# Up projection of a gated MLP in unsplit float32 on column tiles, with the part buffers given to the weight stream

### Which function is being tuned?

```python
def conv_glu_ffn(x, w_up, conv_w, conv_b, w_down):
    u = x @ w_up                                   # 1024 -> 2 * 2816
    u = lax.conv_general_dilated(u, conv_w, window_strides=(1,), padding=((CONV_WIDTH - 1, 0),), ...,
                                 feature_group_count=2 * D_FF) + conv_b      # causal, width 3
    g, val = jnp.split(u, 2, axis=-1)
    return (jax.nn.gelu(g) * val) @ w_down

x = layer_norm(ALPHA * x + mix, ln1_g[l], ln1_b[l])                          # self attention
x = layer_norm(ALPHA * x + memory_cross_attention(x, mem, w_mq[l], w_mkv[l], w_mo[l]), ln2_g[l], ln2_b[l])
x = layer_norm(ALPHA * x + conv_glu_ffn(x, w_up[l], conv_w[l], conv_b[l], w_down[l]), ln3_g[l], ln3_b[l])
```

### What does the change do?

- The up strips are no longer split. Own tokens (64 columns of x1) run as float32 matmuls in two column halves of the array, 256 gate and value columns each. The two front tokens run after them, at the group's end, in four quarter tiles (half of the columns by even or odd k), into one bank that is zeroed once.
- The 128 x 256 sums of own tokens are turned by two transposes; the front tokens are brought to the same banks by two small matmuls with a picking matrix that adds even and odd k. Both now come behind the next group's up matmuls, and the last turn comes one down unit later.
- Part buffers go from eight pairs to six. The two pairs freed become four slots of the stream after the scores, and the twelve buffers of the six pairs become slots once their last strip of mo is used. Up slots are free at the end of their group.
- The float32 x1 is used directly: the high and low copies of it for this stage go away. Several semaphores are merged.

```diff
 def is_native(kind, n):
-    return kind == "down" or kind == "mq"
+    return kind in ("mq", "up", "down")

-LATE_PARTS = 8
-EARLY_SCORED = 11
+SCORED_EXTRA = 4
+PART_EXTRA = 2 * SCORED_PARTS

 def released_at(u):
+    if UNITS[u][0] == "up":
+        return UNIT_AT["up", UNITS[u][1] // 4 * 4 + 3]
...
-    return SPLIT_UNITS[max(n - (PARTS if n < N_EARLY else LATE_PARTS), 0)]
+    return SPLIT_UNITS[max(n - (PARTS if n < N_EARLY else SCORED_PARTS), 0)]

         if UNITS[u] == LATE_AFTER:
-            free += [(UNIT_AT["mv", 3], RING + EXTRA + n, -2) for n in range(LATE_EXTRA)]
+            free += [(UNIT_AT["mv", 3], FIRST_LATE + n, -2) for n in range(LATE_EXTRA)]
+            free += [(SPLIT_UNITS[LAST_USE[part_of_slot(n)]], n, -4) for n in range(FIRST_PART, N_SLOTS)]
+        if UNITS[u] == SCORED_AFTER:
+            free += [(UNIT_AT["wo", 5], FIRST_SCORED + n, -3) for n in range(SCORED_EXTRA)]
...
             # TensorE
-            def up(i, q):
-                n = SPLIT_OF[UNIT_AT["up", 4 * i + q]]
-                hi, lo = part(True, n), part(False, n)
-                parts_wait(pe, n)
-                for k in (2 * q, 2 * q + 1):
-                    cs = slice((k % 2) * 512, (k % 2 + 1) * 512)
-                    for t, (x, w) in enumerate([(in_hi, hi), (in_hi, lo), (in_lo, hi)]):
...
-                        mm = pe.matmul(ps[0:NQ, UP_BANKS[i % 2], :], x[:, k, 0:NQ], w[:, cs],
-                                       start=(k == 0 and t == 0), stop=(k == KT - 1 and t == 2))
-                mm.then_inc(split_used, 1)
+            def up_strip(i, k):
+                u = UNIT_AT["up", 4 * i + k // 2]
+                pe.wait_ge(slot_loaded[SLOT[u]], 16 * LOADS[u])
+                return slot(u)[:, k % 2 * 512:(k % 2 + 1) * 512]
+
+            def up_own(i):
+                if i >= 2:
+                    pe.wait_ge(up_evac, i - 1)
+                for k in range(KT):
+                    w = up_strip(i, k)
+                    if i == 0:
+                        pe.wait_ge(ln_out[1], k // 2 + 1)
+                    for h in range(2):
+                        mm = pe.matmul(ps[OWN * h:OWN * (h + 1), UP_BANKS[i % 2], 0:256], x1[:, k, HALO:NQ],
+                                       w[:, 256 * h:256 * (h + 1)], start=(k == 0), stop=(k == KT - 1),
+                                       skip_group_check=True)
+                mm.then_inc(own_done, 1)
+
+            def up_edge(i):
+                if i == 0:
+                    pe.wait_ge(vec_zeroed, 2)
+                if i >= 1:
+                    pe.wait_ge(edge_evac, i)
+                for k in range(KT):
+                    w = up_strip(i, k)
+                    for h in range(2):
+                        r = 32 * (2 * h + k % 2)
+                        mm = pe.matmul(ps[r:r + HALO, EDGE_BANK, 0:256], x1[:, k, 0:HALO], w[:, 256 * h:256 * (h + 1)],
+                                       start=(k < 2), stop=(k >= KT - 2), skip_group_check=True)
+                    if k % 2 == 1:
+                        mm.then_inc(direct_used, 1)
 
             def turn_up(i):
                 pe.wait_ge(up_evac, i + 1)
                 if i >= 2:
                     pe.wait_ge(value_conv, i - 1)
-                for j in range(4):
-                    mm = pe.transpose(ps[:, UP_T_BANKS[j // 2][i % 2], j % 2 * NQ:(j % 2 + 1) * NQ],
-                                      up_out[:, i % 2, j * P:(j + 1) * P], ident[0:NQ, 0:NQ])
+                by_turn = [ps[:, UP_T_BANKS[g][i % 2], 0:2 * NQ].rearrange("p (j q) -> p j q", j=2) for g in range(2)]
+                for g in range(2):
+                    pe.transpose(by_turn[g][:, :, HALO:NQ], up_out[:, i % 2, g * P:(g + 1) * P], ident[:, :])
+                if i == 0:
+                    pe.wait_ge(ident_used, 1)
+                pe.wait_ge(edge_evac, i + 1)
+                for g in range(2):
+                    mm = pe.matmul(by_turn[g][:, :, 0:HALO], edge_out[:, i % 2, g * P:(g + 1) * P], edge_pick[:, :],
+                                   start=True, stop=True, skip_group_check=True)
                 mm.then_inc(up_turned, 1)

             for i in range(GROUPS):
-                for q in range(4):
...
-                    up(i, q)
-                    if q == 1 and i >= 1:
-                        turn_up(i - 1)
+                up_own(i)
                 if i == 0:
                     keep_residual()
+                up_edge(i)
+                if i >= 1:
+                    turn_up(i - 1)
                 if i >= DOWN_LAG:
                     for j in range(2):
                         down(2 * (i - DOWN_LAG) + j).then_inc(direct_used, 1)
+            down(2 * (GROUPS - DOWN_LAG)).then_inc(direct_used, 1)
             turn_up(GROUPS - 1)
-            for i in range(2 * (GROUPS - DOWN_LAG), FT - 1):
+            for i in range(2 * (GROUPS - DOWN_LAG) + 1, FT - 1):
                 down(i).then_inc(direct_used, 1)
...
             # ScalarE, memory stage
-                if j in (1, 5, 7):
+                if j in (1, 5):
                     round_strip(FIRST_MV + 4 + j // 3)
...
-            for n in range(FIRST_MV + 7, FIRST_MO + 3):
+            for n in range(FIRST_MV + 6, FIRST_MO + 2):
                 round_strip(n)
             copy_values(0)
...
-            for n in range(FIRST_UP, FIRST_UP + 5):
-                round_strip(n)
             find_rstd(1, NQ)
...
-            for c in range(4):
-                round_pair(1, c)
-            for n in range(FIRST_UP + 5, FIRST_UP + LATE_PARTS):
-                round_strip(n)
...
             # VectorE, up stage
+            vec.memset(ps[:, EDGE_BANK, 0:256], 0.0).then_inc(vec_zeroed, 1)
+            def keep_edges(i):
+                vec.wait_ge(direct_used, direct_through("up", 4 * i + 3))
+                if i >= 2:
+                    vec.wait_ge(up_turned, i - 1)
+                vec.tensor_scalar(edge_out[:, i % 2, :], ps[:, EDGE_BANK, 0:256],
+                                  col(COL_VALID), None, ALU.mult).then_inc(edge_evac, 1)
...
             for i in range(GROUPS):
-                split_ahead("up", 4 * i)
-                split_ahead("up", 4 * i + 1)
+                keep_edges(i)
                 if i >= 1:
                     gates(i - 1)
-                split_ahead("up", 4 * i + 2)
-                if i >= 1:
                     values(i - 1)
-                split_ahead("up", 4 * i + 3)
-                if i >= 1:
                     gate(i - 1)
```

More of the change, by code:

```diff
@@ L115 @@
 FIRST_WO, FIRST_MV, FIRST_MO = [split_index(kind, 0) for kind in ("wo", "mv", "mo")]
-FIRST_UP = sum(1 for u in SPLIT_UNITS if u < UNIT_AT["up", 0])
 VALUES_END = [split_index("v", 3) + 1, split_index("v", 7) + 1]
@@ L130, in place_parts @@
     for n in range(N_SPLIT):
[L131 to L136, removed]
+        choices = range(PARTS if n < N_EARLY else SCORED_PARTS)
         since = {p: max([m for m in range(n) if places[m] == p], default=-1) for p in choices}
@@ L142, in place_parts @@
         else:
-            free.append(0 if p < PARTS else N_EARLY if p < SCORED_PARTS else AFTER_SCORES)
+            free.append(0 if p < PARTS else N_EARLY)
         places.append(p)
@@ L159, with part_of_slot @@
 EXTRA = 4
+SCORED_EXTRA = 4
 LATE_EXTRA = 4
+PART_EXTRA = 2 * SCORED_PARTS
+FIRST_SCORED = RING + EXTRA
+FIRST_LATE = FIRST_SCORED + SCORED_EXTRA
+FIRST_PART = FIRST_LATE + LATE_EXTRA
+N_SLOTS = FIRST_PART + PART_EXTRA
+SCORED_AFTER = ("wo", 7)
 LATE_AFTER = ("mo", 3)
+LAST_USE = [max(n for n in range(N_SPLIT) if PART_AT[n] == p) for p in range(SCORED_PARTS)]
+def part_of_slot(s):
+    return (s - FIRST_PART) % SCORED_PARTS
 def released_at(u):
+    if UNITS[u][0] == "up":
+        return UNIT_AT["up", UNITS[u][1] // 4 * 4 + 3]
     if u not in SPLIT_OF:
@@ L271 @@
 UP_T_BANKS = [[0, 1], [2, 3]]
+EDGE_BANK = 5
 DOWN_BANK = 4
@@ L296, in build_layer @@
         scaled_ident = sb("scaled_ident", [P, P])
+        edge_pick = sb("edge_pick", [P, 2 * HALO])
         head_ones = sb("head_ones", [P, P])
@@ L345, in build_layer @@
         k_low.close()
-        w_hi_last = sb("w_hi_last", [P, LATE_PARTS - SCORED_PARTS, STRIP], F32R)
-        w_lo_last = sb("w_lo_last", [P, LATE_PARTS - SCORED_PARTS, STRIP], F32R)
+        scored_extra = sb("scored_extra", [P, SCORED_EXTRA, STRIP])
         extra = sb("extra", [P, EXTRA, STRIP])
[L350 to L353, removed]
+        split_parts = ExitStack()
+        w_hi_more = sb("w_hi_more", [P, SCORED_PARTS - PARTS, STRIP], F32R, split_parts)
+        w_lo_more = sb("w_lo_more", [P, SCORED_PARTS - PARTS, STRIP], F32R, split_parts)
+        w_hi = sb("w_hi", [P, PARTS, STRIP], F32R, split_parts)
+        w_lo = sb("w_lo", [P, PARTS, STRIP], F32R, split_parts)
+        split_parts.close()
+        part_extra = sb("part_extra", [P, PART_EXTRA, STRIP])
         in_hi = sb("in_hi", [P, KT, NX], F32R)
@@ L385, in build_layer @@
         gelu = bias_rows[:, c1:c2].rearrange("p (s g q) -> p s g q", s=2, g=2)
-        up_out = tab[:, 0:2, :]
```

(139 more changed lines are left out.)

33 lines of the change are left out of this document (3 added, 30 removed).

### What does the profiler show before the change?

The page is one execution under the profiler, slowest core; times in us unless marked ns, Lnnn a source line. Parts: engine busy times, 40 slices in busy tenths (PEclk is TensorE's granted clock), DMA queues, the critical chain, the costliest instruction groups (busy, mean ns, idle before and its releaser), DMA issues.

```text
span 318.9 us, 4820 instructions; the slowest of 8 cores (317.7 to 318.9 us)
## 1 busy us (share of the span) xinstructions
PE 307.8 (97%) x1749; PEld 212.5 (67%) x1749; DVE 204.4 (64%) x422; ACT 171.6 (54%) x311; POOL 23.8 (7%) x21
## 2 busy tenths in 40 slices
PE   8999999999999999998999999999899999999991
PEld 7778878566777777665369999976565555555530
DVE  3621343796969568796014447798799999877243
ACT  3653122675466344560125558574599977776240
POOL 0039900600000000000000000000000000000000
PEclk9999999999999999999999999999999999999997
DMA  7999987297200042479999970999999999999801
GB/s 161 299 294 358 330 309 201 91 319 263 66 0 2 0 134 67 132 236 274 309 344 325 352 273 20 290 306 340 335 345 349 300 307 344 347 341 332 269 0 33
DMA packets 21302, 74.91 MB, mean 235 GB/s; under 512 B 2517, under 2 KB 2645, under 8 KB 20957
## 3 DMA queue, kind: packets, MB, share of 16 engines
q1 hardware_dynamic: 20538, 71.29, 69.0%
q10 hardware_dynamic: 741, 3.32, 3.4%
HBM read 74.32 MB, written 0.27 MB: 234 GB/s over the span
## 4 chain that ended last, share of the span: by engine, by line
PE 91%; DVE 5%; issue 2%; ACT 1%; POOL 0%; DVEq 0%; POOLq 0%; ACTq 0%
PE ps L1073 20%; PE ps L683 14%; PE ps L703 11%; PE ps L742 9%; PE ps L1102 6%; PE ps L945 5%; PE ps L873 4%; PE ps L1005 4%; PE ps L661 3%; PE ps L780 2%; PE ps L989 2%; PE ps L956 2%; PE ps L795 2%; PE ps L820 2%; PE ps L654 1%
## 5 line engine op out<-in xcount | busy, mean ns | idle before, releaser
L1148 ACT ACTIVATE w_hi<-ring 128x1024 fp32r<-128x1024 f32 x51 | 53.4, 1060 | 30.4 <-PE ps L683 8.9
L1469 DVE TENSOR_TENSOR w_lo<-ring,w_hi 128x1024 fp32r<-128x1024 f32 x45 | 55.0, 1244 | 9.7 <-ACT w_hi L1148 9.1
L683 PE MATMUL ps<-x_hi,w_hi 128*128 128x512 f32 x64 | 26.2, 410 | 0.1
L703 PE MATMUL ps<-w_hi,x_hi 128*128 128x512 f32 x64 | 25.9, 405 | 0.0
L683 PE MATMUL ps<-x_hi,w_lo 128*128 128x512 f32 x64 | 25.0, 391 | 0.0
L703 PE MATMUL ps<-w_hi,x_lo 128*128 128x512 f32 x64 | 25.0, 391 | 0.0
L683 PE MATMUL ps<-x_lo,w_hi 128*128 128x512 f32 x64 | 25.0, 391 | 0.0
L703 PE MATMUL ps<-w_lo,x_hi 128*128 128x512 f32 x64 | 25.0, 390 | 0.0
L1228 ACT ACTIVATE prob_rows<-prob_rows,neg_max 66x512 f32<-66x512 f32 x20 | 14.3, 717 | 13.7 <-DVE neg_max L1599 13.7
L1401 ACT ACTIVATE bias_rows<-ps,cols 128x64 f32<-128x64 f32 x44 | 15.1, 405 | 10.2 <-PE ps L1082 10.1
L1528 DVE TENSOR_TENSOR k_lo<-ps,k_hi 128x512 fp32r<-128x512 f32 x8 | 5.5, 692 | 21.9 <-ACT k_hi L1154 21.9
(11 more groups left out here) (246 smaller groups left out, 668.2 us busy)
## 6 DMA issues: line engine op xcount, KB each, us to landing
ring<-stream SPq DMA_DIRECT2D x97, 512.0 KB, 10.9
extra<-stream SPq DMA_DIRECT2D x19, 512.0 KB, 13.4
prob_rows<-stream SPq DMA_DIRECT2D x6, 512.0 KB, 13.4
forget_rows<-stream SPq DMA_DIRECT2D x6, 512.0 KB, 13.7
x_raw<-x_window SPq DMA_DIRECT2D x8, 256.0 KB, 7.7
ring<-stream SPq DMA_DIRECT2D x4, 256.0 KB, 8.1
mem_t<-mem_cols ACTq DMA_DIRECT2D x1, 1024.0 KB, 10.9
mem_tok<-mem_rows ACTq DMA_DIRECT2D x1, 1024.0 KB, 15.8
```

What stands on the lines that cost most here:

```text
L683: mm = pe.matmul(ps[:, bank, :], w[:, rows], x[:, k, :], start=(k == 0 and t == 0), stop=(k == KT - 1 and t == 2))
L703: mm = pe.matmul(ps[:, tok, :], x[:, 2 * q + k, ts], w[:, cs], start=(q == 0 and k == 0 and t == 0), stop=(q == 3 and k == 1 and t == 2))
L1148: act.activation(part(True, n), slot(u), ACT.Copy).then_inc(part_hi, 1)
L1469: vec.tensor_tensor(part(False, n), slot(u), part(True, n).bitcast(F32), ALU.subtract)\
```

### How long did it take before?

| | before |
|---|---|
| time, median of 3 runs | 322.05 us (322.0 to 322.16) |
| span of the profiled execution, slowest core | 318.9 us (cores 317.7 to 318.9) |
| mean granted TensorE clock, slowest core | 0.993 |
| TensorE matmul busy | 307.8 us, 97% |
| VectorE busy | 204.4 us, 64% |
| ScalarE busy | 171.6 us, 54% |
| DMA | 74.91 MB, mean 235 GB/s |
| chain that ended last, share of TensorE | 91% |

### What did the forecast say?

The prediction took TensorE to bound the kernel where the change acts. Equal up matmuls, overhead +2.8, start -0.5, late gate +0.6 and ScalarE delay +0.4 summed to +3.3 us, giving 325.3 us, range 320.5 to 333.0.

### Did it help?

New time over old: 1.0072, so slower.

The changed kernel takes 324.34 us (median of 9 runs, 323.67 to 326.2) against 322.05 us (median of 9 runs, 321.91 to 324.32), a ratio of 1.0072 with a 95% interval of 1.0045 to 1.0099: slower by 2.3 us.

A forecast was written before the change was run, and what follows sets the result against it.

The forecast's parts named there:

- TensorE bounds the stage, and the splits are off its path: Up/down stage: TensorE is busy every microsecond from 240 to 262 us; removing the splits was taken to save no time.
- Earlier weights are worth nothing: Weight stream of the up/down stage: loads that come earlier gain 0 us, as the stream is off the path.
- Own tokens in column halves: Up matmuls of a group: own tokens 3.7 us plus front tokens 1.8 us, equal to the old 5.5 us.
- The overhead: Each group: one more tile-shape change and four tiny matmuls in the turn, 0.25 us more, 11 groups, +2.8 us.
- The in_hi copy in front of the stage, its hand-over and the slow start: Ahead of the up matmuls: removing the 0.32 us copy with its hand-over and slow start gives -0.5 us.
- The last gate would come late: End of the stage: turn 9 moves behind the last up matmuls, delaying the gate for the downs hiding it, +0.6 us.
- Two part buffers less: Memory stage: fewer part buffers delay ScalarE once by a fraction of a split, +0.4 us.
- The strongest way to the other side: Up/down stage: overheads vanish between queued tiles and TensorE loses its last small waits, 320.8 us; any faster outcome had 0.18.
- Two quarter tiles at a time: Front tokens: if only two quarter tiles run together, edges cost another 1.8 us a group, near 345 us; no own chance given.

### Why was the prediction right, and which of its steps were not?

**The main cause of the measured +2.3 us (interval +1.4 to +3.2) is the larger turn on TensorE, which the cheaper up matmuls pay back only in part.** The stage that the change rebuilt, from the first up matmul to the last down matmul, grew by 1.6 to 1.8 us on every core; where the rest of the 2.3 us comes from stays open. A turn takes 0.71 us where it took 0.25 us. Half of the new turn, 0.34 us, is the two small float32 matmuls that bring the two front tokens in: with them left out of nine turns the stage took 3.10 us less, and the kernel 319.78 us against 321.38 us for the kernel before on the same chip. The balance of the stage, which grew from 86.7 to 88.4 us on core 5 (the tail is what runs behind the first two down units that follow the last group):

| term, core 5 | us |
|---|---|
| turns 0 to 9: 10 x 0.71 against 2.6 | +4.5 |
| up matmuls and residual, 11 groups | -3.6 |
| tail: 6.52 against 5.73 | +0.8 |
| sum | +1.7 |

*TensorE bounds the stage, and the splits are off its path.* Right. From 240 to 262 us TensorE is busy for 22.00 of 22.00 us in both kernels. With as many and as large copies and subtractions given back to ScalarE and VectorE in groups 0 to 8 as the splits had been, the stage took 88.36 to 88.37 us, the same as without them.

*Earlier weights are worth nothing.* The traces agree: in the window from 300 to 304 us the DMA share fell from 0.37 to 0.00, and TensorE was busy all of it in both kernels.

*Own tokens in column halves would cost 3.7 us and front tokens in quarter tiles 1.8 us, together what 24 split matmuls cost, 5.5 us.* The mechanism was right, two sizes were not. The front tokens took 1.84 us; on two tiles at a time the same 32 records took 3.55 us, so the four quarter tiles run together. The own tokens took 3.45 us behind down units, 3.60 us behind a turn and 3.67 us in the first group. The estimate of 0.23 us a step was too high for them: 3.45 us are 16 steps of 0.216. The cost of the old matmuls was taken too low: 5.5 us is twice the 2.77 us of the half group behind a turn, but the half behind down units took 2.93 us, so a group took 5.70 us against 5.29 us for the new one. That is a gain of 0.41 us in each of the seven groups behind down units and of about 0.2 in each of the first four, where the prediction had none.

*The overhead would be 0.25 us a group, for one more change of tile shape and the small matmuls in the turn.* The term was mis-sized: the turn alone grew by 0.46 us a group, 4.5 us over ten turns. The two errors, 0.2 us a group too little here and 0.3 too much above, have opposite signs. Together the groups cost 0.9 us and the last turn 0.3 us, where the prediction had 2.8 us. With the other steps below, the terms as measured on core 5 add up to +1.4 us (groups and last turn +1.2, late gate +0.5, start -0.25, ScalarE nothing), and not to +3.3. That the forecast came within 1 us of the median is in part luck.

Why two matmuls of 4 streamed columns cost 0.34 us no run shows directly; their weight loads point to it. The rows, core 5 (minimum, median and maximum ns, then starts and shapes), L1135 the small matmuls, L1117 the front tokens, L1130 the transposes of the turn, L1082 the transposes of the kernel before:

```profile
L1135 PEld LDWEIGHTS ps<-edge_pick,tab_rows x44: 190/192/192, 237.0 to 308.2; 128*128 128x128 f32 x44
L1135 PE MATMUL ps<-edge_pick,tab_rows x44: 172/252/253, 237.1 to 308.2; 128*128 128x4 f32 x44
L1117 PEld LDWEIGHTS ps<-ring,tab_rows x152: 80/85/85, 229.8 to 303.7; 128*2 128x2 f32 x152
L1130 PEld LDWEIGHTS ps<-ident,tab_rows x22: 138/140/144, 236.8 to 307.7; 128*128 128x128 f32 x22
L1082 PEld LDWEIGHTS ps<-ident,tab_rows x44: 138/142/143, 234.6 to 306.4; 66*128 66x128 f32 x44
```

The four loads of one turn in the timeline:

```profile
304.39 0.53 PEld L1135 LDWEIGHTS ps<-edge_pick,tab_rows 128*128 128x128 f32 x4
```

A small matmul streams 4 columns, but it has to load 128 columns of weights first, in each of its two passes; that load lasts 192 ns where the load of 2 columns lasts 85 ns. The four loads overlap: they take 0.53 us together, so they start 0.11 us apart. That the loads set the 0.34 us is an argument from these rows; no run changed the loaded columns alone. The Trainium skill, page "TensorE: Matmul & The Clock Gate", section "LDWEIGHTS (loading the stationary operand)", says that the time of a weight load goes with its number of columns and not with the depth of the contraction. These rows agree on the depth, as the transposes' loads of 128 columns lasted 142 ns with 66 rows and 140 ns with 128; on the columns they agree in direction, but 128 columns lasted 192 ns for a small matmul and 140 ns for a transpose.

The change of tile shape shows as the own tokens' 3.60 us behind a full-array turn against 3.45 us behind down units, which use the same halves: 0.15 us. One of the groups with 3.60 us:

```profile
241.20 1.84 PE ps L1117 x32
...
243.41 0.34 PE ps L1135 x4
243.75 3.60 PE ps L1100 x32
```

The kernel before paid as much for going from halves to the full array: 2.93 us for the twelve up matmuls behind down units against 2.77 us for the twelve behind a turn. How much of the 0.37 us of the new transposes, which come behind quarter tiles, is such a change is not shown. The Trainium skill, page "TensorEngine Tiling (Array Packing)", section "Key Properties", says that a change of tiling mode drains the engine; the 0.15 us, in either direction, fits that.

*The in_hi copy in front of the stage, its hand-over and the slow start would save 0.5 us.* Near in size: about half came ahead of the stage and half in its first group. From the end of the last mo matmul to the first up matmul core 5 took 3.74 us against 3.99, 0.25 us less. The copy of 0.32 us and its hand-over of 0.04 us are gone, but 0.13 us of issue now stands ahead of the first up matmul. Before and after:

```profile
224.97 0.32 ACT in_hi L1296
225.29 0.04 issue
225.33 5.74 PE ps L1073 x24
```

```profile
224.46 0.47 PE ps L901 x4
224.92 0.13 issue
225.06 3.67 PE ps L1100 x32
```

The first group's up matmuls then took 3.67 + 1.84 = 5.51 us against 5.74, the other 0.2 us, which the balance above counts among the up matmuls.

*The last gate would come late, +0.6 us.* Right in kind and near in size. The tail is 0.8 us longer. With the last turn ahead of all the last seven down units again, the stage took 87.88 us, so the later place costs 0.48 us; the other 0.3 us is the turn itself, 0.73 us where the last turn before took 0.40. Only 0.28 us of the 0.48 is TensorE waiting for the gate.

*Two part buffers less would delay ScalarE in the memory stage, +0.4 us.* This did not happen. From the first mq matmul (149.4 us before, 149.3 us after, core 5) to the start of the last mo matmul (220.9 us in both) it is 71.5 us before and 71.6 us after.

*The strongest way to the other side was that the overheads vanish between queued tiles and TensorE loses its last small waits, 320.8 us.* The overheads did not vanish: the turn alone was longer in every group. Without them the forecast's own sum gives 322.5 us; for the other 1.7 us it names no row, and TensorE had no gap to lose from 240 to 262 us. *Two quarter tiles at a time would give 345 us.* The front tokens run on two tiles gave 18.85 us more in the stage and a kernel of 342.48 us, near the 1.8 us a group of the forecast; on four tiles they run at once.

*What stays open.* The stage and its start together account for +1.5 us on core 5, and the span of that core grew by 1.4 us. The median of the times grew by 2.3 us. The time is that of the slowest core, and in the nine runs of the changed kernel the slowest core was 1.6 us behind the middle one (medians 322.0 and 320.4 us). On the chip of the experiments less is open: the kernel with the split work given back, whose stage is as long as the changed kernel's, took 1.94 us more than the kernel before, its middle core 1.8 us more, and its slowest core was 0.7 us behind the middle one (0.8 and 0.9 us in the runs without the small matmuls and with the last turn put back, 1.0 us in the kernel before). In the profiled execution of the changed kernel one core, the slowest, began the stage at 226.5 us and the others at 224.3 to 225.2 us; it had lost that time before 72 us, where the change touches only names of semaphores and the place of buffers. No experiment was made on whether the change causes it.

### What carries over to other kernels?

Taking work from engines that nobody waits for is worth nothing, even when they are almost full: VectorE and ScalarE lost 87 us of work here, and with some 74 us of it given back the stage was no longer. Look at what a matmul loads and not only at what it streams: two matmuls with 4 streamed columns and 128 columns of weights cost 0.34 us a group, and with them left out of nine turns the kernel was 1.6 us faster than before in place of slower. When independent column tiles are at hand, use all of them: four quarter tiles did in 1.84 us what two at a time did in 3.55 us. On the last group, put the step that starts the longest chain on other engines ahead of the work that can hide it (0.48 us here).

### What did the runs show of the hardware?

- Float32 matmuls with two stationary columns each ran four at once in quarter tiles, at 0.23 us for four records of 256 streamed columns (1.84 us for 32), and two at once on half tiles, at 0.22 us for two records (3.55 us for 32). On quarter tiles the records followed each other at 58 ns on average, so neither issue nor weight loading set the 111 ns a record of the half tiles.
- With 64 stationary columns on two half tiles, 256 streamed float32 columns took 0.216 us for two records (3.45 us for 32), less than the 0.231 us that one fp32r matmul of 512 columns took in the full array (2.77 us for 12).
- Going from a full-array turn to half tiles cost 0.15 us more than staying on half tiles (3.60 against 3.45 us); going from half tiles to full-array matmuls cost 0.16 us more than staying there (2.93 against 2.77 us).
- Weight loads of float32 matmuls lasted 85 ns for 2 columns and 192 ns for 128 columns. In transposes a load of 128 columns lasted 140 ns with 128 rows and 142 ns with 66.
